# Tile 1's gates in the other accumulator bank, and the sample's queries ahead of the one-hot products

## The chip, the cores and the metric

One core of one Trainium2 chip runs the whole program. The metric is the device time of one execution in microseconds (us). Each kernel is executed several times; the median is quoted with the lowest and the highest.

## What is computed

One layer of a streaming encoder, for two groups of requests that share the weights: a prompt of 256 frames (two tiles of 128 rows) and eight running streams with 16 new frames each (one more tile of 128 rows). All is 32-bit float.

```
h    = RMSNorm(x);  proj = h @ w_in        # queries, keys, values of two branches, an indexer, 4 x 512 gate columns
oA   = attention over the top-k keys that the indexer picks (branch A)
oB   = attention over a band of keys with a learned bias    (branch B)
x    = x + (sigmoid(gA) * (oA @ w_br_a) + sigmoid(gB) * (oB @ w_br_b)) @ w_out
h2   = RMSNorm(x)
q    = h2 @ w_pq;  for each of 8 heads the 16 best of 16384 experts, g = softmax of their scores
x    = x + sum over the 128 picked experts e of  g_e * gelu(u[e] . h2) * v[e]
```

## The kernel before

**Tiles and lanes.** Tile 0 is lane `first` (A in the code), tile 1 lane `second` (B), the streams' tile lane `sample` (C). Tile 0 goes through the layer alone. After that GpSimd (POOL) gathers rows of `u` with indirect DMAs, one row for each of 128 tokens (512 KB) at a time, into a ring of six, and VectorE (DVE) takes one dot product per gathered row (L1735): 128 for tile 0, 128 for tile 1, 128 for the sample, and then 128 rows of `v` for the sample (L1740). For tiles 0 and 1 the sum over `v` isn't gathered: the weights of the experts are laid out as a dense matrix by one-hot products (`dense_weights`), and TensorE (PE) multiplies it with all of `v`, which streams in as 128 blocks (L1345, 1024 matmuls).

**Places.** All other work of tiles 1 and 2 is woven into this stream of rows. A *place* is four gathered rows. Every engine runs its own list of generators; each generator yields the place of its next step, and an engine goes through the places in halves and at each of them through its generators in a fixed order. So a place only sets the order of an engine's instructions; it is not a clock. VectorE alone is tied to the rows, since it uses two of them per half place; the other engines are tied to it by semaphores. Tile 0's rows are places 0 to 32, tile 1's 32 to 64, the sample's 64 to 96, the rows of `v` 96 to 128. The places of tile 1's steps stand in `SECOND_AT`, of the sample's in `SAMPLE_AT`, of its router queries in `QUERY`, of the routing (choice of experts on VectorE) in `ROUTE`.

**Tile 1's gates.** Four blocks of 512 gate columns, each sixteen matmuls (L1067, `gates`), copied out through a sigmoid by ScalarE (ACT, L782, `gate_copies`). The weights of a block are 2 MB; SyncE (SP) loads them (L464) into two ring slots in turn, so that block 2 can be loaded once block 0 has been used, block 3 once block 1 has. Between the gates PE runs tile 1's attention: head transposes (L1019), scores (L1142), and for each of four pairs of heads a transpose of the probabilities and a product with the values (L1180). ScalarE's exponentials for the softmax are L831, VectorE's part of it L1558 to L1567. VectorE clears `qm` (L1491) for the sample's indexer after tile 1's last gate block, since `qm` lies on tile 1's transposed input. `select` (L1509 to L1526) is VectorE's choice of the 64 best index scores.

**The sample's end and queries.** `x1_added` (L1594) adds the output projection (L1264), then come scale and norm (L1598), the transposes, and the router queries: per quarter two halves of 32 small matmuls (L1293), which ScalarE copies out half a place later (L888), and then eight scores (L1302).

**One-hot products of tile 0.** 32 groups from place 44 on. For each VectorE compares (L1714), ScalarE makes two operands of it (L978, L985), PE multiplies (L1330) and ScalarE puts the result away (L957). The operands are double-buffered. Tile 1's 32 groups follow at place 64.5 and are made on ScalarE and VectorE (L982, L989, L1722). In PE's list `dense_weights(0)` stands ahead of `queries(C)`.

Of the kernel before, what the change touches and what calls it, by code (L numbers as in the profile page):

```python
# [73 lines left out]
class Lane:  # L74


    def __init__(self, name, group, t, hT, qT, kT, keys, values, ikT, iqT, oT, merged, merge_tmp, mergedT, gates, h2T,
# [20 lines left out]
LATE_PROJ = [0.5, 2, 4, 4, 5.5, 7, 8.5]  # L98
LATE_COPY = [p + 1 for p in LATE_PROJ]
LATE_NORM = [p + 1.5 for p in LATE_PROJ]  # L100
SECOND_AT = dict(index_heads=5, index=6, heads_a=7, select=7.5, score_a=[8], soft_a=9.5, values_a=[12.5, 13, 13, 13.5],
                 heads_b=11.5, score_b=[12], soft_b=13, values_b=[15.5, 16, 16, 16.5],
                 gates=[10, 13.5, 14, 14.5], gate_copy=[10.5, 13.5, 14.5, 15], branch=[17, 18.5], merge=20, out=[20.5, 22], scale=24, h2=24.5)
SAMPLE_AT = dict(index_heads=5.5, heads_a=12, index=16.5, select=21, score_a=[21.5, 22.5, 23.5, 24], soft_a=26,
                 values_a=[27.5, 28, 28.5, 29.5], heads_b=26.5, score_b=[29.5, 31, 32, 33], soft_b=35.5,
                 values_b=[38, 38.5, 39, 39.5], gates=[33.5, 34.5, 37, 39.5], gate_copy=[36.5, 36.5, 37.5, 40],
                 branch=[42.5, 44], merge=45.5, out=[46.5, 48], scale=49.5, h2=50.5)
AT = dict(first=FIRST_AT, second=SECOND_AT, sample=SAMPLE_AT)


FIRST = -9
QUERY = dict(first=[-8, -4, -3, -2], second=[25, 27, 29, 31], sample=[51, 53, 54, 56.5])


def query_at(lane, n, part, lag=0):
# [4 lines left out]
def route_at(first):  # L120
    return [first + 0.5 * n for n in range(6)]
# [1 line left out]

ROUTE = [[[-7, -7, -5, -5, -3, -3], [-1, -1, 0, 0.5, 1, 1.5]] + [route_at(6), route_at(17)],
         [route_at(m) for m in (27.5, 31, 34.5, 38.5)],
         [route_at(m) for m in (53.5, 57.5, 75, 80)]]


SOFT_ENDS = [24, 48]
# [19 lines left out]
def build(nc, i, o):  # L149

    with ExitStack() as ctx:
# [156 lines left out]
        sumA, sumB = accum[0][:, :], accum[1][:, :]  # L308
# [115 lines left out]
        def to(G, name):  # L424
            return S(f"{G.name}_{name}")
# [298 lines left out]
        def _(act):  # L724
# [48 lines left out]
            def gate_copies(L):  # L773
                for n, at in enumerate(AT[L.name]["gate_copy"]):
                    yield at
                    act.wait_ge(to(L, "gate_done"), n + 1)
                    if L is C and n == 0:
                        act.wait_ge(to(C, "logits_read"), 1)
                        act.wait_ge(S("state_stored"), 16 * 15)
                    bank = {"first": [sumB, sumB, sumA, sumA], "second": [sumA] * 4,  # L780
                            "sample": [sumA, sumB, sumA, sumA]}[L.name][n]
                    act.activation(L.gates[:, n * 512:n * 512 + 512], bank, ACT.Sigmoid).then_inc(to(L, "gate_copied"), 1)  # L782

# [224 lines left out]
        def _(pe):  # L1008
# [41 lines left out]
            def gates(L):  # L1050
                for n, at in enumerate(AT[L.name]["gates"]):
                    yield at
                    if L is A:
                        bank = [sumB, sumB, sumA, sumA][n]
                        pe.wait_ge(*[(to(GF, "group_copied"), 6), (to(A, "gate_copied"), 1), (to(A, "attended"), 1),
                                     (to(A, "gate_copied"), 3)][n])
                    elif L is B:
                        bank = sumA
                        pe.wait_ge(*[(to(GL, "group_copied"), 13), (to(B, "attended"), 1), (to(B, "gate_copied"), 2),
                                     (to(B, "gate_copied"), 3)][n])  # L1060
                    else:
                        bank = [sumA, sumB, sumA, sumA][n]
                        pe.wait_ge(*[(to(B, "router_copied"), 4), (to(C, "attended"), 1), (to(C, "gate_copied"), 1),
                                     (to(C, "gate_copied"), 3)][n])
                    weights_wait(pe, L.name, f"gate{n}")
                    for c in range(DC):
                        ins = pe.matmul(bank, L.hT[:, c, :], slot_weights(L.name, f"gate{n}")[:, c, :],  # L1067
                                        start=c == 0, stop=c == DC - 1)
                    ins.then_inc(to(L, "gate_done"), 1)
# [83 lines left out]
            def values(L, br):  # L1153
# [3 lines left out]
                if L is A:  # L1157
                    pe.wait_ge(*[(to(GF, "group_copied"), 7), (to(A, "gate_copied"), 2)][br])
                elif L is B:
                    pe.wait_ge(to(B, "gate_copied"), [1, 4][br])  # L1160
                else:
                    pe.wait_ge(*[(to(GL, "group_copied"), 14), (to(C, "gate_copied"), 2)][br])
                for hp in range(PAIRS):
                    yield AT[L.name]["values_" + "ab"[br]][hp]

# [140 lines left out]
            def dense_weights(t):  # L1306
# [11 lines left out]
                for g in range(TGROUPS):  # L1318
# [10 lines left out]
                    for j in range(TOKENS):  # L1329
# [2 lines left out]
                    ins.then_inc(S("built"), 1)  # L1332

            between = [laid(x) for x in (queries(A), project(GL, LATE_PROJ), attention(B), gates(B), finish(B),
                                         attention(C), gates(C), finish(C), queries(B), dense_weights(0), queries(C),
                                         dense_weights(1))]
            start_laid(between)
            for m in range(2 * TILES * STEPS):
# [26 lines left out]
        def _(v):  # L1365
# [204 lines left out]
            def finish(L):  # L1570
# [17 lines left out]
                if L is C:  # L1588
                    v.wait_ge(S(f"x_in{SAMPLE}"), 32)
                for n in range(2):  # L1590
                    yield at["out"][n] + 1
                    v.wait_ge(to(L, "out_done"), n + 1)
                    part = x1[:, L.tile, n * 512:n * 512 + 512]
                    step(v.tensor_tensor(part, L.out_banks[n], part, ALU.add), name + "_x1_added")  # L1594
# [200 lines left out]
```

## Time and profile before

| what | us |
|---|---|
| median of 3 runs (lowest, highest) | 1328.63 (1326.47, 1329.54) |
| span of the profiled execution, first to last instruction | 1322.6 |
| median of the runs less this span | 6.0 |
| PE, DVE, POOL, ACT busy in the span | 1087.9, 961.1, 651.1, 307.8 |
| PE busy in L1345 | 440.1 |
| moved by DMA over the span | 460.63 MB, 348 GB/s |

The profile is of one execution. Of that execution the page gives the span and no other time, so sums are made against the span, and the 6.0 us to the median of the runs are kept as they are. Times of single rows count from the span's start. A busy PE is not PE at its peak, since its matmuls are pipelined and their ends modelled. "PEclk" is the granted clock as a share of 2.4 GHz: 1.00 is 2.4 GHz and 0.50 is 1.2 GHz.

### The profile page before, as it was taken

The numbers are of one execution on the slowest core, as the hardware profiler recorded it, in microseconds if no ns is written. First come the engines' busy times: TensorE is split into PE (matmuls) and PEld (weight loads), VectorE is DVE, ScalarE is ACT, GpSimd is POOL, SyncE is SP. The second block draws the span as 40 slices with busy tenths as digits, with TensorE's granted clock in tenths as the row PEclk, the third lists the DMA queues.
The fourth block names the chain that finished last, engine by engine and source line by source line (L and its number), as shares of the span: only waits on it lengthen the run. The fifth ranks groups of instructions, "written<-read, shape, count | busy, mean of one in ns | idle before, by whom it ended". The sixth has DMA issues, their size and how long they took to land.

```text
span 1322.6 us, 12992 instructions
## 1 busy us (share of the span) xinstructions
PE 1087.9 (82%) x4321; PEld 728.7 (55%) x4321; DVE 961.1 (73%) x2083; ACT 307.8 (23%) x844; POOL 651.1 (49%) x570
## 2 busy tenths in 40 slices
PE   6988899896686668685667636699999999999997
PEld 3444683444243567342456625566666666666664
DVE  2731288898589798996888789988956566666666
ACT  2240222223211123120544648940000000000000
POOL 1210047466545665466664576566544444444443
PEclk9999899995798789878778856789999999999999
DMA  8996479869989999999998788789999999999998
GB/s 326 325 371 241 156 291 376 329 222 394 366 310 334 385 362 383 383 391 385 356 355 294 256 308 278 232 297 409 407 405 409 409 409 409 410 409 409 409 408 324
DMA packets 167347, 460.63 MB, mean 348 GB/s; under 512 B 14912, under 2 KB 36848, under 8 KB 167024
## 3 DMA queue, kind: packets, MB, share of 16 engines
q0 software_dynamic: 74784, 271.66, 54.4%
q1 hardware_dynamic: 92496, 188.14, 38.4%
q8 instruction: 34, 0.56, 0.2%
q14 instruction: 33, 0.27, 0.1%
HBM read 453.41 MB, written 6.34 MB: 348 GB/s over the span
## 4 chain that ended last, share of the span: by engine, by line
DMA 36%; PE 26%; DVE 20%; ACT 8%; POOL 5%; issue 5%; SPq 1%; DVEq 0%; ACTq 0%
DMA rows_ring<-in_peer_v,expert 17%; DMA rows_ring<-in_peer_u,expert 13%; DVE rows_ring L1735 8%; POOL rows_ring L706 4%; PE wide L1293 4%; PE accumA L1046 3%; PE accumB L1046 3%; DMA ring<-in_w_in 3%; DVE x L1740 3%; PE accumA L1067 2%; ACT hot L982 2%; DMA arena<-in_w_in 2%; ACT arena L739 1%; DMA bias_rows<-arena 1%; ACT hot L989 1%
## 5 line engine op out<-in xcount | busy, mean ns | idle before, releaser
L706 POOL DMA_INDIRECT rows_ring<-in_peer_u,expert x384 | 485.5, 1264 | 373.2 <-DVE dots L1735 272.1
L1735 DVE CUSTOM_DVE_ANT_0 rows_ring<-rows_ring,arena 128x1024 f32<-128x1024 f32 x384 | 458.7, 1223 | 90.6 <-DMA rows_ring<-in_peer_u,expert 87.6
L1345 PE MATMUL wide<-ring,arena 128*128 128x512 f32 x1024 | 440.1, 592 | 0.7 <-issue 0.7
L1345 PEld LDWEIGHTS wide<-ring,arena 128*128 128x128 f32 x1024 | 302.2, 295 | 138.1 <-issue 1.5
L1740 DVE SCALAR_TENSOR_TENSOR x<-rows_ring,dots,x 128x1024 f32<-128x1024 f32 x128 | 164.4, 1285 | 93.6 <-DMA rows_ring<-in_peer_v,expert 93.0
L706 POOL DMA_INDIRECT rows_ring<-in_peer_v,expert x128 | 122.2, 955 | 141.9 <-DVE x L1740 132.1
L1019 PE MATMUL transB<-ident,arena 128*128 128x128 f32 x165 | 31.4, 318 | 25.0 <-ACT arena L739 13.8
L1330 PE MATMUL transA<-arena,hot 128*128 128x128 f32 x128 | 24.7, 353 | 30.5 <-issue 28.8
L739 ACT ACTIVATE arena<-transB 128x512 f32<-128x512 f32 (+2 forms) x44 | 24.7, 564 | 101.9 <-PE transB L1019 99.5
L1330 PE MATMUL accumA<-arena,hot 128*128 128x128 f32 x128 | 23.4, 340 | 28.8 <-issue 27.1
L1019 PE MATMUL transA<-ident,arena 128*128 128x128 f32 x94 | 20.7, 353 | 31.2 <-DVE arena L1372 8.1
L1046 PE MATMUL accumA<-ring,arena 128*128 128x512 f32 (+1 forms) x96 | 40.2, 576 | 4.3 <-DMA ring<-in_w_in 3.2
L985 ACT ACTIVATE arena<-arena,turned 128x128 f32<-128x128 bf16 x128 | 41.5, 399 | 0.0
L1293 PE MATMUL wide<-arena 128*128 128x128 f32 x320 | 39.9, 289 | 0.8 <-ACT arena L739 0.8
L982 ACT ACTIVATE hot<-iota,turned 128x128 f32<-128x128 f32 x128 | 40.5, 390 | 0.0
L621 POOL TENSOR_SCALAR ssx<-ssx 128x1 f32<-128x1 f32 x6 | 3.1, 511 | 75.6 <-ACT rows_ring L727 67.4
L1293 PEld LDWEIGHTS wide<-arena 128*128 128x128 f32 x320 | 39.4, 206 | 1.1 <-issue 1.1
L1330 PEld LDWEIGHTS transA<-arena,hot 128*128 128x128 f32 x128 | 21.5, 253 | 33.6 <-issue 33.4
L1019 PEld LDWEIGHTS transB<-ident,arena 128*128 128x128 f32 x165 | 21.4, 160 | 33.3 <-ACT arena L739 17.7
L1330 PEld LDWEIGHTS accumA<-arena,hot 128*128 128x128 f32 x128 | 20.6, 243 | 32.6 <-issue 32.6
L1722 DVE TENSOR_SCALAR gain<-iota,turned 128x128 f32<-128x128 f32 x128 | 35.6, 363 | 3.3 <-PE accumA L1330 3.3
L1330 PE MATMUL transA<-gain,hot 128*128 128x128 f32 x128 | 27.2, 379 | 12.3 <-ACT hot L989 11.4
(303 smaller groups left out, 1434.7 us busy)
## 6 DMA issues: line engine op xcount, KB each, us to landing
ring<-in_peer_v SPq DMA_DIRECT2D x128, 512.0 KB, 6.8
arena<-in_w_in SPq DMA_DIRECT2D x15, 2048.0 KB, 15.9
ring<-in_w_in SPq DMA_DIRECT2D x9, 2048.0 KB, 16.8
arena<-in_w_pq SPq DMA_DIRECT2D x7, 2048.0 KB, 13.3
ring<-in_w_pq SPq DMA_DIRECT2D x5, 2048.0 KB, 15.7
arena<-in_w_out SPq DMA_DIRECT2D x4, 2048.0 KB, 10.6
arena<-in_w_br_a SPq DMA_DIRECT2D x3, 2048.0 KB, 16.6
ring<-in_w_br_b SPq DMA_DIRECT2D x3, 2048.0 KB, 9.1
```

What stands on the lines that cost most here:

```text
L706: pool.indirect_dma_start(rowbuf[:, n % ROWS, :], None, u_rows if n < U_ROWS else v_rows, index).then_inc(S(f"rows{n % ROWS}"), 16)
L739: ins = act.activation(dst, src, ACT.Copy)
L982: act.activation(hot2[:, n % 2, j * P:j * P + P], iota[:, :], ACT.Abs, bias=turned[:, 1, tok:tok + 1]).then_inc(S("apart"), 1)
L985: ins = act.activation(hot1[0][:, g % 2, j * P:j * P + P], both[:, g % 2, 0, :, j], ACT.Copy, scale=turned[:, 2, tok:tok + 1])
L1019: ins = pe.transpose(L.trans[n % count][:, m * P:m * P + P], src, ident[:, :])
L1046: ins = pe.matmul(accum[u % 2][:, 0:GROUPS[g][2]], L.hT[:, c, :], slot_weights(G.name, name)[:, c, :], start=c == 0, stop=c == DC - 1)
L1293: ins = pe.matmul(L.query_banks[k % 2][:, 0:P], slot_weights(L.name, f"pq{q}")[:, c, k * P:k * P + P], L.h2T[:, c, :], start=c == 0, stop= ...
L1330: ins = pe.matmul(built[(g + 1) % 2][:, j * P:j * P + P], hot2[:, n % 2, j * P:j * P + P], hot1[t][:, n % 2, j * P:j * P + P], start=True, ...
L1345: return pe.matmul(wide[:, 2 * t + half, :], dense[t][:, :, b], vblock[:, b % VBLOCKS, half * 512:half * 512 + 512], start=b == 0, stop=b ...
L1722: ins = v.tensor_scalar(hot1[t][:, n % 2, j * P:j * P + P], iota[:, :], turned[:, 0, tok:tok + 1], turned[:, 2, tok:tok + 1], ALU.is_equal ...
L1735: v.tensor_tensor_reduce(row, row, h2[:, t, :], 1.0, 0.0, ALU.mult, ALU.add, dots[:, t, k:k + 1]).then_inc(S("row_used"), 1)
L1740: v.scalar_tensor_tensor(out=x1[:, SAMPLE, :], in0=row, scalar=dots[:, SAMPLE, k:k + 1], in1=x1[:, SAMPLE, :], op0=ALU.mult, op1=ALU.add). ...
```

## The change

Four things. Tile 1's gate blocks 1 to 3 accumulate in bank `sumB`, not in `sumA` which the products with the values use, so block 1 waits for the end of the late projection and not for the first branch of attention; the places of blocks 1 and 2 and of their copies move ahead (blocks at 12 and 13.5, copies at 12.5 and 14). Tile 1's `values_b` and the sample's `values_a` wait for what the new banks need. The selection of tile 1 moves from place 7.5 to 8, and VectorE's addition of the sample's output projection from 1 to 1.5 places behind the matmuls. The sample's scale, norm, queries and routing move half a place to a place back, and in PE's list its queries stand ahead of the one-hot products of tile 0.

```diff
-SECOND_AT = dict(index_heads=5, index=6, heads_a=7, select=7.5, ...
+SECOND_AT = dict(index_heads=5, index=6, heads_a=7, select=8, ...
-                 gates=[10, 13.5, 14, 14.5], gate_copy=[10.5, 13.5, 14.5, 15], ...
+                 gates=[10, 12, 13.5, 14.5], gate_copy=[10.5, 12.5, 14, 15], ...
...
-                 branch=[42.5, 44], merge=45.5, out=[46.5, 48], scale=49.5, h2=50.5)
+                 branch=[42.5, 44], merge=45.5, out=[46.5, 48], scale=50, h2=51.5)
...
-QUERY = dict(first=[-8, -4, -3, -2], second=[25, 27, 29, 31], sample=[51, 53, 54, 56.5])
+QUERY = dict(first=[-8, -4, -3, -2], second=[25, 27, 29, 31], sample=[52, 54, 55, 57])
...
-         [route_at(m) for m in (53.5, 57.5, 75, 80)]]
+         [route_at(m) for m in (54.5, 58, 75, 80)]]
...
-                    bank = {"first": [sumB, sumB, sumA, sumA], "second": [sumA] * 4,
+                    bank = {"first": [sumB, sumB, sumA, sumA], "second": [sumA, sumB, sumB, sumB],
...
-                        bank = sumA
-                        pe.wait_ge(*[(to(GL, "group_copied"), 13), (to(B, "attended"), 1), (to(B, "gate_copied"), 2),
+                        bank = [sumA, sumB, sumB, sumB][n]
+                        pe.wait_ge(*[(to(GL, "group_copied"), 13), (to(GL, "group_copied"), 14), (to(B, "gate_copied"), 2),
                                      (to(B, "gate_copied"), 3)][n])
...
                 elif L is B:
-                    pe.wait_ge(to(B, "gate_copied"), [1, 4][br])
+                    pe.wait_ge(*[(to(B, "gate_copied"), 1), (to(B, "attended"), 1)][br])
                 else:
-                    pe.wait_ge(*[(to(GL, "group_copied"), 14), (to(C, "gate_copied"), 2)][br])
+                    pe.wait_ge(*[(to(B, "gate_copied"), 4), (to(C, "gate_copied"), 2)][br])
...
-                                         attention(C), gates(C), finish(C), queries(B), dense_weights(0), queries(C),
+                                         attention(C), gates(C), finish(C), queries(B), queries(C), dense_weights(0),
                                          dense_weights(1))]
...
-                    yield at["out"][n] + 1
+                    yield at["out"][n] + (1.5 if L is C else 1)
                     v.wait_ge(to(L, "out_done"), n + 1)
```

## Rows read from the trace of the kernel before

**Rows 1.** Busy us (and instructions) per engine, PEclk, DMA share, GB/s by stretch

```profile
360.00:378.00 18.00, 14.52 (x97) 7.64 (x96) 10.65 (x26) 4.87 (x7) 6.05 (x4) 0.94 0.72 243
378.00:402.00 24.00, 15.98 (x141) 8.35 (x139) 23.21 (x73) 0.23 (x1) 12.57 (x11) 0.95 1.01 377
...
795.00:873.00 78.00, 53.82 (x259) 46.01 (x259) 74.26 (x199) 74.35 (x197) 47.72 (x37) 0.71 0.76 248
873.00:1313.00 440.00, 439.37 (x1023) 302.20 (x1024) 296.99 (x448) 6.80 (x10) 218.96 (x215) 1.00 1.02 405
```

**Rows 2.** Timeline of DVE, 246 to 404: start, us, instruction, [idle before, releaser]

```profile
265.02 0.35 DVE L1509 TENSOR_SCALAR arena<-arena 128x256 f32<-128x256 f32 x1 [4.69 <-ACT arena L868]
...
325.20 2.48 DVE L1558 SCALAR_TENSOR_TENSOR arena<-wide,arena 128x1024 f32<-128x1024 f32 x2 [0.97 <-PE transA L1019]
...
342.68 0.20 DVE L1566 RECIPROCAL rowinv<-rowsum 128x8 f32<-128x8 f32 x1 [1.99 <-ACT arena L831]
...
367.25 1.98 DVE L1491 MEMSET arena<- 128x2304 f32 x1 [15.87 <-PE accumA L1067]
```

**Rows 3.** Timeline of PE, 293 to 384

```profile
305.33 1.12 PE L1019 MATMUL transA<-ident,arena 128*128 128x128 f32 x4 [4.58 <-DVE arena L1447]
...
327.61 9.04 PE L1067 MATMUL accumA<-ring,arena 128*128 128x512 f32 x16 [0.71 <-ACT arena L845]
...
356.88 9.75 PE L1067 MATMUL accumA<-ring,arena 128*128 128x512 f32 x16 [12.40 <-DMA ring<-in_w_in]
...
369.27 0.66 PE L1019 MATMUL transA<-ident,arena 128*128 128x128 f32 x4
...
371.21 0.66 PE L1019 MATMUL transA<-ident,arena 128*128 128x128 f32 x4
```

**Rows 4.** Timeline of SP: the loads of gate blocks 1, 2 and 3

```profile
293.92 0.37 SPq L464 DMA_DIRECT2D ring<-in_w_in  x1
...
306.34 7.20 SPq L464 DMA_DIRECT2D arena<-in_w_in  x1
336.69 0.37 SPq L464 DMA_DIRECT2D ring<-in_w_in  x1
```

**Rows 5.** Line 464 in stretches 293:295, 306:314, 336:338: from issue to landing

```profile
DMA to landing us min/median/max: 15.0/15.0/15.0
...
DMA to landing us min/median/max: 28.1/28.1/28.1
...
DMA to landing us min/median/max: 20.1/20.1/20.1
```

**Rows 6.** Timeline of ACT, 296 to 378

```profile
336.69 0.60 ACT L782 ACTIVATE arena<-accumA 128x512 f32<-128x512 f32 x1 [9.13 <-PE accumA L1067]
...
338.60 0.51 ACT L831 ACTIVATE arena<-arena,rowmax 128x256 f32<-128x256 f32 x1
```

**Rows 7.** DMA queues, 300 to 336: packets, MB, time of 16 engines

```profile
q0 software_dynamic: 2765, 9.96, 70.7%
q1 hardware_dynamic: 3635, 4.17, 33.2%
```

**Rows 8.** DVE groups, 640 to 765: count, busy us, mean ns, idle before, releaser

```profile
L1735 DVE CUSTOM_DVE_ANT_0 rows_ring<-rows_ring,arena 128x1024 f32<-128x1024 f32 x53 | 62.9, 1220 | 4.5 <-DMA rows_ring<-in_peer_u,expert 4.4
L1714 DVE TENSOR_TENSOR arena<-arena 128x1024 bf16<-128x1024 bf16 x24 | 16.6, 691 | 12.5 <-ACT arena L985 12.2
...
L1594 DVE TENSOR_TENSOR x<-wide,x 128x512 f32<-128x512 f32 x2 | 1.4, 692 | 6.3 <-PE wide L1264 6.3
```

**Rows 9.** Timelines of ACT and PE, one turn of 689 to 700

```profile
689.59 0.66 ACT L978 ACTIVATE hot<-arena 128x512 f32<-128x512 bf16 x1
...
696.43 0.65 ACT L978 ACTIVATE hot<-arena 128x512 f32<-128x512 bf16 x1
...
691.52 1.13 PE L1330 MATMUL transA<-arena,hot 128*128 128x128 f32 x8 [2.14 <-issue]
692.49 3.74 PE L1293 MATMUL wide<-arena 128*128 128x128 f32 x32
```

More of the change, by code:

```diff
@@ L100 @@
 LATE_NORM = [p + 1.5 for p in LATE_PROJ]
-SECOND_AT = dict(index_heads=5, index=6, heads_a=7, select=7.5, score_a=[8], soft_a=9.5, values_a=[12.5, 13, 13, 13.5],
+SECOND_AT = dict(index_heads=5, index=6, heads_a=7, select=8, score_a=[8], soft_a=9.5, values_a=[12.5, 13, 13, 13.5],
                  heads_b=11.5, score_b=[12], soft_b=13, values_b=[15.5, 16, 16, 16.5],
-                 gates=[10, 13.5, 14, 14.5], gate_copy=[10.5, 13.5, 14.5, 15], branch=[17, 18.5], merge=20, out=[20.5, 22], scale=24, h2=24.5)
+                 gates=[10, 12, 13.5, 14.5], gate_copy=[10.5, 12.5, 14, 15], branch=[17, 18.5], merge=20, out=[20.5, 22], scale=24, h2=24.5)
 SAMPLE_AT = dict(index_heads=5.5, heads_a=12, index=16.5, select=21, score_a=[21.5, 22.5, 23.5, 24], soft_a=26,
```

## The prediction

> **What bounds the kernel now.** I read the busy times by stretch first, from the end backwards. In the last 440 us PE is busy for 439.37, at the full clock of 2.4 GHz, and the DMA engines move 405 GB/s [rows 1]. So the dense products with `v` and the streams of rows and blocks are both at their limit there, and nothing of the change lies there. The end moves by as much as the start of that stretch does. Ahead of it, from 795 to 873, ScalarE is busy for 74.35 of 78 us with tile 1's one-hot operands, which start at place 64 [rows 1]. That stretch is also fixed in length. What counts is therefore when place 64 is reached, and places are counted by VectorE. So the second view is VectorE's timeline and its idle times, and there are four of size: 4.69 us ahead of tile 1's selection, 15.87 us ahead of the clearing of `qm` [rows 2], 6.3 us ahead of the two additions of the sample's output projection, and 12.2 us ahead of the one-hot compares, in four pieces, the longest 6.3 us by the chain of waits [rows 8]. Each has its edit here.
>
> The longest, read back: VectorE waits at 351.4 for gate block 3, whose matmuls start at 356.88 after PE has stood for 12.40 us waiting for their weights [rows 2, 3]. The load was issued at 336.69, the moment that block 1 had been used [rows 3, 4], and landed 20.1 us later [rows 5]. Block 1 had been late because it had to wait for the first branch's products to leave `sumA`, and started at 327.61 [rows 3], although its own weights, issued at 293.92, had landed 15.0 us later, at 308.9 [rows 4, 5]. During this stall the row stream dries up too: from 360 to 378 the DMA engines move 243 GB/s [rows 1].
>
> **Tile 1's gates.** Block 1 now stands at place 12, behind the scores of the second branch and ahead of the sample's head transposes and of `values_a`. Nothing is added: 64 gate matmuls before, 64 after; four copies, four loads. What counts is order.
>
> *Selection.* VectorE takes two more rows (1.22 us each [rows 8]) and that place's routing steps before it waits for the index scores. The gain is at least 2.4 us and at most the wait, 4.69 [rows 2]; I take 4, because the routing steps come ahead as well. It reaches PE as well: PE stood for 4.58 us until 305.33 for tile 1's head keys from VectorE [rows 3], and SP issues block 2's weights behind the same event, at 306.34 [rows 4]. So the heads start at about 301 and block 2's load at about 302.3.
>
> *Block 1.* The transposes and scores that follow the heads end by about 308 even at half the clock, so PE now waits for the weights until 308.9. With the 9.04 us of the block before [rows 3] it ends at 318.0 instead of 336.65. Queued behind it on PE are the sample's head transposes and `values_a`. A turn of transpose, copy and product takes 1.94 us at the full clock (369.27 to 371.21 [rows 3]); with about 2 us for the sample's heads, the last probability transpose ends at 318.0 + 2 + 3 x 1.94 + 0.7 = 326.5. VectorE's second softmax (L1558) waits for that transpose, so it starts at 326.8, not at 325.20 [rows 2]. This is the new wait of the change, and it costs VectorE about 1.6 us against before; at half the clock it would be 4.
>
> *Exponentials.* Before, they started at 338.60, behind the copy of block 1 at 336.69 in ScalarE's list [rows 6], and VectorE then waited 1.99 us for them [rows 2]. The copy is now ahead of them, and this wait goes. From L1558 to the wait for block 3 VectorE took 325.20 to 351.38; without the 1.99 that is 24.2 us, so it arrives at 326.8 + 24.2 = 351.0.
>
> *Block 3.* Its load is issued at 318.0, but block 2's is still ahead of it in SP's queue: 302.3 + 28.1 [rows 5] = 330.4. From 300 to 336 the weights and caches got 4.17 MB in 36 us beside the gathers [rows 7], so 2.10 MB take 18.1 us: 348.5. If instead it takes the 20.1 us from issue to landing of before, it lands at 338.1. I take 347.5, near the first, since gathers compete in this stretch. Matmuls of 9.75 us [rows 3] end at 357.2, and VectorE clears `qm` at 357.4 instead of 367.25: **a gain of 10 us**. Bounds: landing at 338.1 leaves VectorE's own arrival at 351.0 as the limit (16); two landings of 28.1 us one behind the other end at 368 (0). ScalarE's extra reordering and the new waits of `values_b` and of the sample's `values_a` cost nothing: what they wait for is done some 20 us or more earlier.
>
> Here the Trainium skill speaks against the edit: "DMA: Bandwidth & Descriptors", section on queues, rings and completion order, has each DMA engine go round the queues that hold work, packet by packet. The rows show 33.2% of the engines' time for SP's queue against 70.7% for the gathers [rows 7], not half each. By an even share block 3 would land some 6 us earlier than I take, and the gain would be near 16 for PE, but with the gathers slowed it would be paid back in rows. The sum here goes by the measured shares.
>
> Behind the stall VectorE is busy for 23.21 of 24 us from 378 to 402, with the DMA at 377 of 405 GB/s [rows 1]: 7% in hand for rows that are now not prefetched during a stall. I take no further loss, and 4 us as the bound.
>
> **The sample's output and queries.** *Additions.* With one compare (0.69) and two rows (2.44) ahead of it [rows 8], the first addition hides 3.1 us of its wait and the second all of its 1.1, together 4.2 of 6.3. But rows arrive only just in time here (4.4 us of waiting for them in the stretch [rows 8]), and a shorter stall prefetches less. I take **2.5**, bounds 0 and 4.2. Scale, norm, transposes and GpSimd's row scale move with them and keep their distances: nothing, and about a row's 1.2 us if one of them comes to stand bare.
>
> *Queries ahead of products.* Before, it is a loop over one half place: ScalarE's operands (L978 at 689.59), PE's product (691.52, 1.13 us), then the half quarter of queries (692.49, 3.74 us), whose copy stands ahead of the next operands in ScalarE's list, which start at 696.43 [rows 9]: 6.84 us a turn, while VectorE needs 3.1 for two rows and a compare. With the queries first, they run on PE while ScalarE makes the operands of that place: a turn is 1.13 + 3.74 = 4.9 on PE and about 3 on ScalarE. The operands' double buffer takes up the rest in places that also hold routing steps (5 us or more a half place on VectorE); in the plain ones some 2 of the 12.2 us stay. Two more I leave to rows that must now come faster. **Gain 8**; bounds 4 (the loop only gets shorter by the overlap in one quarter of four) and 12.2. The queries themselves come a place later, and the routing too; the sample's first row is needed at place 64 less the ring's six, 62.5, and its routing now ends at 57: over five places of cover.
>
> **Sum.** 10 + 2.5 + 8 = 20.5. Span 1322.6 - 20.5 = 1302.1, and with the 6.0 us by which the runs' median lies above the span, **1308.1 us**, 1.5% under 1328.63. Less than 0.2%, 2.7 us, can't be told from no change here.
>
> **Rivals.** *Transfers take the first gain.* The 10 us go back as waits for rows and weights, because the stretch is full but for the hole from 360 to 378; only the sample's 10.5 us stay: 1318. For it: the shares of [rows 7]; against: that hole holds (405 - 243) / 405 x 18 = 7.2 us of unused transfer time, and there was more during the selection's wait. *The sample's waits move, not go.* ScalarE then waits for queries whose products stand behind them, or VectorE for rows; only 10 us stay: 1318.6. For it: compares still need operands two turns back; against: the turn gets shorter on PE by more than VectorE needs. *Nothing reaches place 64*, some later stall takes both: 1328. Against it: from place 20 on I find no wait on VectorE of over 3.7 us that doesn't belong to the change. *Slower.* Block 1 stands on PE ahead of `values_a` with its weights not there. If they land at time L, `qm` can't be cleared before L + 9.04 + 8.5 + 0.3 + 24.2 = L + 42. It costs as much as the old stall from L = 325 on, and beats the sample's 10.5 us too from 336: 43 us after the issue. The longest landing of the three was 28.1 [rows 5], so this needs far worse crowding; at 340 it would be 1333.
>
> **Chances.** Forecast 0.55, transfers 0.16, sample's waits 0.17, nothing 0.06, slower 0.06. Faster 0.88, same 0.06, slower 0.06. The range runs from both upper bounds nearly met (16 + 2.5 + 10 gives 1300; 1298 with a little more) to the two one-sided rivals with 2 us of loss: 1298 to 1320.
>
> **What would show it.** In the profile after: the selection without its 4.69 us wait; PE's gap before 305 gone and one of 1 to 3 us before block 1, which writes `accumB`; block 3's load issued near 318 and VectorE's wait for its matmuls down from 15.87 to about 6; VectorE's wait at L1558 up; the four waits for L985 down from 12.2 to about 2, the additions' from 6.3 to about 2; the 440 us at the end as long as before. It would be wrong if block 3's weights still landed near 356, or if waits for rows (L1735) between places 12 and 20 or 48 and 60 grew by as much as the others fell.

## The result

| | kernel before | changed kernel |
|---|---|---|
| first measurement: median (lowest, highest) of 9 runs each | 1329.54 (1324.3, 1338.02) | 1315.95 (1303.98, 1322.57) |
| ratio, with its 95% interval | | 0.989 (0.985 to 0.993) |
| second measurement, later: 27 and 12 runs | 1326.73 (1319.05, 1335.79) | 1315.88 (1305.67, 1323.23) |
| ratio, with its 95% interval | | 0.9915 (0.989 to 0.994) |
| span of the profiled execution | 1322.6 | 1307.5 |

The change makes the kernel faster by about 1%: 10.9 to 13.6 us between the medians, where 20.5 were forecast. The time lies in the range and some 8 us above the forecast. Single executions of either kernel spread over 14 to 19 us, so a single profile shows what happened in it, and not the typical case. This matters below: the profile of the changed kernel (an execution of 1309.25 us) is one of its faster ones.

**Stretches of the changed kernel.** The columns are those of [rows 1]; its place 64 comes at about 775.

```profile
360.00:378.00 18.00, 12.58 (x92) 6.56 (x93) 16.64 (x63) 1.88 (x2) 8.43 (x7) 0.88 1.04 367
378.00:402.00 24.00, 19.15 (x108) 9.52 (x107) 23.20 (x51) 3.19 (x4) 14.79 (x11) 0.81 1.04 390
780.00:858.00 78.00, 53.45 (x257) 45.79 (x258) 74.92 (x205) 74.53 (x195) 48.03 (x37) 0.72 0.76 246
858.00:1298.00 440.00, 439.94 (x1021) 301.32 (x1020) 294.59 (x442) 5.36 (x9) 230.00 (x213) 1.00 1.02 404
```

The last two lines are those of before, moved: 74.5 us of ScalarE, then 440 us of products at 404 GB/s. The hole from 360 to 378 is filled, 367 GB/s for 243.

**VectorE's timeline**, the same instructions as in [rows 2]:

```profile
266.96 0.35 DVE L1509 TENSOR_SCALAR arena<-arena 128x256 f32<-128x256 f32 x1 [1.06 <-ACT arena L868]
...
325.82 2.48 DVE L1558 SCALAR_TENSOR_TENSOR arena<-wide,arena 128x1024 f32<-128x1024 f32 x2 [5.65 <-PE transA L1019]
343.46 0.20 DVE L1566 RECIPROCAL rowinv<-rowsum 128x8 f32<-128x8 f32 x1
352.94 1.98 DVE L1491 MEMSET arena<- 128x2304 f32 x1 [0.99 <-PE accumB L1067]
```

The selection waits 1.06 us for 4.69, the exponentials' 1.99 are gone, and `qm` is cleared at 352.94 for 367.25, with a wait of 0.99 for 15.87. In its place stands 5.65 us at L1558.

**PE's timeline**, where [rows 3] were:

```profile
302.53 0.60 PE L1019 MATMUL transA<-ident,arena 128*128 128x128 f32 x4
...
310.53 7.11 PE L1067 MATMUL accumB<-ring,arena 128*128 128x512 f32 x16 [3.23 <-DMA ring<-in_w_in]
...
325.06 0.66 PE L1019 MATMUL transA<-ident,arena 128*128 128x128 f32 x4
335.33 9.17 PE L1067 MATMUL accumB<-arena 128*128 128x512 f32 x16 [8.26 <-DMA arena<-in_w_in]
345.19 7.13 PE L1067 MATMUL accumB<-ring,arena 128*128 128x512 f32 x16 [0.69 <-ACT arena L782]
```

**SP's timeline**, as in [rows 4]:

```profile
295.86 0.37 SPq L464 DMA_DIRECT2D ring<-in_w_in  x1
302.26 4.70 SPq L524 DMA_DIRECT2D arena<-in_cache_a_k  x2
307.01 10.04 SPq L464 DMA_DIRECT2D arena<-in_w_in  x1
317.67 4.68 SPq L464 DMA_DIRECT2D ring<-in_w_in  x1
```

Block 1 starts at 310.53 and ends at 317.64, where 318.0 was forecast; its weights landed 14.7 us after their issue (310.53 less 295.86). Block 2's load is issued at 307.01 and not at 302.3, since two cache loads stand ahead of it, and PE waits 8.26 us for it. Block 3's load is issued at 317.67, and at 345.19 block 3 no longer waits for weights but for ScalarE's copy of block 2.

**VectorE's groups around the sample's end and queries**, 620 to 775 us, the stretch that answers to [rows 8]:

```profile
L1735 DVE CUSTOM_DVE_ANT_0 rows_ring<-rows_ring,arena 128x1024 f32<-128x1024 f32 x76 | 90.9, 1222 | 12.3 <-DMA rows_ring<-in_peer_u,expert 11.9
L1714 DVE TENSOR_TENSOR arena<-arena 128x1024 bf16<-128x1024 bf16 x31 | 21.5, 693 | 4.5 <-ACT arena L985 4.1
...
L1594 DVE TENSOR_TENSOR x<-wide,x 128x512 f32<-128x512 f32 x2 | 1.4, 691 | 0.9 <-PE wide L1264 0.9
```

The wait for L985 falls from 12.2 to 4.1, the additions' from 6.3 to 0.9; the waits for rows are 11.9 in this longer stretch. And a wait that the profile of the kernel before does not have stands at place 36, where VectorE's softmax of the sample's second branch waits for the scores from PE, and PE for a key cache (the profile names no releaser for L1558, but PE's last scores end at 536.06):

```profile
536.17 2.48 DVE L1558 SCALAR_TENSOR_TENSOR arena<-wide,arena 128x1024 f32<-128x1024 f32 x2 [4.48 <-issue]
```

```profile
528.24 1.11 PE L1019 MATMUL transB<-ident,arena 128*128 128x128 f32 x4 [13.66 <-DMA arena<-in_cache_b_k]
```

**One table for all kernels.** Place m is reached when VectorE starts row 4m (L1735 or L1740 on its timeline). Each number is from one profiled execution, and all but those of the last column are less the kernel before's own profile. The second column is how far place 20 moved beyond place 0; the third and fourth what was lost (+) or gained (-) from place 34 to 36 and from 47 to 64; the fifth the last row's move beyond place 0's. The sixth is the sum of VectorE's waits from 250 to 410 us (29.6 before).

| kernel | to 20 | 34 to 36 | 47 to 64 | last row | waits 250:410 |
|---|---|---|---|---|---|
| the change, first profile | -14.2 | +4.9 | -8.8 | -16.7 | 15.8 |
| the change, second profile | -4.3 | +5.0 | -9.8 | -9.7 | 25.6 |
| tile 1's gates alone | -10.5 | +7.0 | +4.3 | +1.0 | 19.5 |
| the selection alone | -0.4 | +1.0 | +5.1 | +4.1 | 29.6 |
| the sample's part alone | -2.7 | +6.5 | -10.0 | -3.6 | 28.2 |
| key cache 7 first | -3.2 | +0.4 | -9.0 | -10.5 | 27.1 |
| blocks at the old places | -4.1 | +1.1 | -10.0 | -15.4 | 25.7 |
| key caches later | -7.8 | +1.0 | -8.5 | -11.6 | 21.6 |
| both loads moved | -3.5 | +0.7 | -10.8 | -10.3 | 25.1 |
| selection back | -9.2 | +5.2 | -10.4 | -12.6 | 19.5 |
| key caches last, cache 7 first | -5.6 | +0.8 | -9.2 | -11.8 | 24.3 |
| both moved, selection back | -7.3 | +0.4 | -8.0 | -13.8 | 21.6 |

PE's order alone (below) has no row, since its profiled execution was a slow one (1329.25 us, where the median is 1317.17). The two kernels whose sample is untouched lose 4.3 and 5.1 us between 47 and 64, so the execution profiled before was quick there. It may have been at place 36 too: the sample's part alone changes nothing ahead of place 44 and yet loses 6.5 us there.

### The profile page after: what moved, and what is told of

Its sections match the earlier page's. It is cut to its first block, busy times and chain, and to the rows that moved or that the text cites. A ratio compares the mean times of both kernels' runs of the same rounds, so it can differ in the third digit from the quotient of the medians.

```text
span 1307.5 us, 12992 instructions
## 1 busy us (share of the span) xinstructions
PE 1080.9 (83%) x4321; PEld 724.4 (55%) x4321; DVE 961.8 (74%) x2083; ACT 307.7 (24%) x844; POOL 670.4 (51%) x570
## 4 chain that ended last, share of the span: by engine, by line
DMA 40%; DVE 20%; PE 19%; ACT 7%; POOL 5%; issue 4%; SPq 4%; DVEq 0%; ACTq 0%; POOLq 0%
DMA rows_ring<-in_peer_v,expert 16%; DMA rows_ring<-in_peer_u,expert 12%; DVE rows_ring L1735 8%; POOL rows_ring L706 5%; DMA arena<-in_w_in 4%; PE wide L1293 3%; DVE x L1740 3%; PE accumB L1067 2%; DMA ring<-in_w_in 2%; ACT hot L982 2%; DMA arena<-in_cache_b_k 2%; PE accumB L1046 2%; SPq L492 2%; DMA arena<-in_w_out 2%; PE accumA L1046 2%
## 5 line engine op out<-in xcount | busy, mean ns | idle before, releaser
L706 POOL DMA_INDIRECT rows_ring<-in_peer_u,expert x384 | 499.8, 1302 | 343.8 <-DVE dots L1735 239.9
L1735 DVE CUSTOM_DVE_ANT_0 rows_ring<-rows_ring,arena 128x1024 f32<-128x1024 f32 x384 | 459.2, 1224 | 99.1 <-DMA rows_ring<-in_peer_u,expert 96.0
L1740 DVE SCALAR_TENSOR_TENSOR x<-rows_ring,dots,x 128x1024 f32<-128x1024 f32 x128 | 164.4, 1285 | 94.1 <-DMA rows_ring<-in_peer_v,expert 93.5
L706 POOL DMA_INDIRECT rows_ring<-in_peer_v,expert x128 | 127.2, 993 | 137.4 <-DVE x L1740 126.6
L1019 PE MATMUL transB<-ident,arena 128*128 128x128 f32 x165 | 31.2, 317 | 31.6 <-ACT arena L739 13.8
L1330 PE MATMUL transA<-arena,hot 128*128 128x128 f32 x128 | 24.2, 349 | 25.6 <-issue 24.0
L1330 PE MATMUL accumA<-arena,hot 128*128 128x128 f32 x128 | 24.1, 348 | 24.2 <-issue 22.6
L985 ACT ACTIVATE arena<-arena,turned 128x128 f32<-128x128 bf16 x128 | 41.5, 397 | 0.0
L1330 PE MATMUL accumA<-gain,hot 128*128 128x128 f32 x128 | 27.6, 383 | 14.4 <-ACT hot L989 14.4
L1046 PE MATMUL accumA<-arena 128*128 128x512 f32 x80 | 35.3, 594 | 2.7 <-ACT accumA L770 1.9
## 6 DMA issues: line engine op xcount, KB each, us to landing
arena<-in_w_in SPq DMA_DIRECT2D x15, 2048.0 KB, 15.9
arena<-in_w_pq SPq DMA_DIRECT2D x7, 2048.0 KB, 13.6
```

Source lines behind the costliest of these rows:

```text
L706: pool.indirect_dma_start(rowbuf[:, n % ROWS, :], None, u_rows if n < U_ROWS else v_rows, index).then_inc(S(f"rows{n % ROWS}"), 16)
L985: ins = act.activation(hot1[0][:, g % 2, j * P:j * P + P], both[:, g % 2, 0, :, j], ACT.Copy, scale=turned[:, 2, tok:tok + 1])
L1019: ins = pe.transpose(L.trans[n % count][:, m * P:m * P + P], src, ident[:, :])
L1046: ins = pe.matmul(accum[u % 2][:, 0:GROUPS[g][2]], L.hT[:, c, :], slot_weights(G.name, name)[:, c, :], start=c == 0, stop=c == DC - 1)
L1330: ins = pe.matmul(built[(g + 1) % 2][:, j * P:j * P + P], hot2[:, n % 2, j * P:j * P + P], hot1[t][:, n % 2, j * P:j * P + P], start=True, ...
L1735: v.tensor_tensor_reduce(row, row, h2[:, t, :], 1.0, 0.0, ALU.mult, ALU.add, dots[:, t, k:k + 1]).then_inc(S("row_used"), 1)
```

## The experiments

**Tile 1's gates alone**, on the kernel before.

```diff
-                 gates=[10, 13.5, 14, 14.5], gate_copy=[10.5, 13.5, 14.5, 15], branch=[17, 18.5], ...
+                 gates=[10, 12, 13.5, 14.5], gate_copy=[10.5, 12.5, 14, 15], branch=[17, 18.5], ...
...
-                        bank = sumA
+                        bank = [sumA, sumB, sumB, sumB][n]
```

With it go the copies' bank and the three new waits of the change.

> Only tile 1's gates on the kernel before: bank, places and waits of blocks 1 to 3; the selection stays at 7.5 and the sample is untouched. Theory: the gates alone pay about 9 to 10 us by place 20 (the 13.9 us of the whole first part less the 4 us of the selection), and about 4 to 5 of them are given back at places 34 to 36, where the sample's last key cache (number 7) lands behind its gate block 0; end 4 to 6 us earlier than before, a ratio near 0.996. Rival 1, the selection carries the first part: under 4 us at place 20 and nothing at the end, 1.000. Rival 2, nothing is given back at the cache: 9 to 10 us at the end, 0.993.

Median 1322.42 (12 runs) against 1324.42, ratio 0.996 (0.993 to 0.999). The ratio with its interval is not the quotient of the two medians, which is 0.9985 here: between the medians lie 2.0 us, by the ratio it is 5.3. In the profile 10.5 us are gained by place 20 and 7.0 lost again at place 36, and 4.3 more from place 47 to 64. The main theory holds by the ratio, and the first rival falls: the gates pay without the selection, but little.

**The selection alone**, on the kernel before.

```diff
-SECOND_AT = dict(index_heads=5, index=6, heads_a=7, select=7.5, ...
+SECOND_AT = dict(index_heads=5, index=6, heads_a=7, select=8, ...
```

> Only tile 1's selection at place 8 for 7.5 on the kernel before. Theory: its wait of 4.69 us goes, but gate block 3 still has its weights some 20 us after block 1, which starts only when the first branch's products have left the bank; about 2 to 4 us at place 20, 0 to 3 at the end, a ratio of 0.998 to 1.000. Rival: the selection was what held the stretch, since heads and block 2's load hang on it: 10 us or more at place 20, and 0.993 or lower.

Median 1326.95, ratio 1.0008 (0.998 to 1.004). The selection's wait falls to 1.5 us, and the wait before `qm` is 20.3 for 15.9: nothing is gained by place 20 and nothing at the end. Its 4 us were another 4 us of the wait behind it.

**The sample's part alone**, on the kernel before: besides these lines the scale, the norm and the routing, as in the change.

```diff
-second=[25, 27, 29, 31], sample=[51, 53, 54, 56.5])
+second=[25, 27, 29, 31], sample=[52, 54, 55, 57])
...
-                    yield at["out"][n] + 1
+                    yield at["out"][n] + (1.5 if L is C else 1)
...
-queries(B), dense_weights(0), queries(C),
+queries(B), queries(C), dense_weights(0),
```

> Only the sample's part on the kernel before: additions at 1.5, scale, norm, queries and routing later, queries ahead of the one-hot products in PE's list. Theory: 3 to 5 us between places 47 and 52 and about 9 more to place 60, of which some 3 come back as waits for rows up to place 64: 8 to 11 us at the end, a ratio of 0.992 to 0.994. Rival, the sample's gain in the whole change was only there because rows had been fetched ahead by an earlier arrival: under 5 us at the end, 0.997 or more.

Median 1312.6, ratio 0.990 (0.987 to 0.993), 12.8 us. VectorE's wait for L985 is 4.0 us in this stretch, the additions' 3.4. The rival falls: this part needs nothing of the other. The profiled execution, 1322.34 us, is one of this kernel's slowest. Of VectorE's waits in it from 500 to 560 us this is the longest (us, times, longest), the one at place 36, though up to place 44 this kernel has the instructions of the kernel before in the same order:

```profile
DVE arena L1558 <- issue: 5.9, 1, 5.9
```

So that wait doesn't need a gain ahead of it.

**PE's order alone**, on the kernel before, all places as there.

```diff
-queries(B), dense_weights(0), queries(C),
+queries(B), queries(C), dense_weights(0),
```

> Only the order of PE's list on the kernel before: the sample's queries ahead of the one-hot products, at the places of before. Theory: the loop over one half place goes by the order alone, so the four waits of VectorE for L985 fall from 12.2 us to under 4 and place 64 comes 5 to 8 us earlier, while the additions' wait of 6.3 us stays; a ratio of 0.994 to 0.996. Rival, the places carry it: the waits for L985 stay above 8 us and the ratio is 0.998 or more.

Median 1317.17, ratio 0.992 (0.989 to 0.995), some 10 us. More than expected, and the greater part of the sample's 12.8. In its profile VectorE doesn't wait for L985 at all and the additions' wait is 5.9 us, as the theory has it.

**The change once more**, with no edit.

> The whole change as it is, once more, beside the two versions that start from it. A ratio near 0.989 to the kernel before as in its first measurement. If the loss at places 34 to 36 is a race of transfers and no fixed cost, its profile shows another loss there than the 4.9 us of the first profile (0 to 7 us); a fixed cost would show 4 to 6 again.

Ratio 0.9915 (0.989 to 0.994). Place 36 costs 5.0 us again, as a fixed cost would. What was not expected stands earlier:

```profile
DVE rows_ring L1735 <- DMA rows_ring<-in_peer_u,expert: 12.5, 12, 1.9
DVE arena L1558 <- PE transA L1019: 11.4, 1, 11.4
DVE arena L1509 <- ACT arena L868: 1.3, 1, 1.3
DVE arena L1491 <- issue: 0.4, 1, 0.4
```

These are VectorE's waits from 250 to 410 us: us, times, longest. The same view of its first profile has 8.1, 5.6, 1.1 and 1.0. The cause is on PE, where block 1's weights were late:

```profile
315.48 9.21 PE L1067 MATMUL accumB<-ring,arena 128*128 128x512 f32 x16 [5.66 <-DMA ring<-in_w_in]
```

```profile
DMA to landing us min/median/max: 17.0/17.0/17.0
```

Block 1's weights landed 17.0 us after their issue and not 14.7; PE stood longer (5.66 us for 3.23) and then ran the block in 9.21 us for 7.11; the transposes behind it came that much later, and L1558 started at 332.88 for 325.82. `qm` was cleared at 362.44, only 4.8 us ahead of [rows 2].

**Key cache 7 first**, on the change.

```diff
             cache_load("k", 6)
+            cache_load("k", 7)
             weights("sample", "gate0")
-            cache_load("k", 7)
```

> The whole change, and in SP's list the sample's key cache 7 is loaded ahead of its gate block 0. Theory: cache 7 is issued near 497 instead of 501.7 and has no 2 MB of weights beside it, so it lands 8 us or more earlier; PE's stand of 13.66 us before its transposes falls below 6, the 4.48 us wait of VectorE at L1558 goes, and the end is 4 to 5 us earlier than in the change as it is: span near 1303, a ratio near 0.985 to the kernel before. Rival, the stretch is short of transfer time as a whole: cache 7 comes earlier but rows or gate block 0 come as much later, and the end is within 1 us of the change as it is, a ratio of 0.989.

Median 1312.97 (6 runs) against 1324.42, ratio 0.989 (0.984 to 0.993). SP's and VectorE's timelines:

```profile
503.94 6.58 SPq L524 DMA_DIRECT2D arena<-in_cache_b_k  x2
510.56 5.41 SPq L464 DMA_DIRECT2D arena<-in_w_in  x1
```

```profile
542.79 2.48 DVE L1558 SCALAR_TENSOR_TENSOR arena<-wide,arena 128x1024 f32<-128x1024 f32 x2
```

The wait is gone, as in all four kernels with this order (0.4 to 0.8 us from place 34 to 36; without it 1.0 to 7.0). At the end of this execution it doesn't show; block 1's weights were late again, 17.8 us, and L1558 waited 11.3 us. So the place is settled, its worth at the end is not.

**Blocks at the old places**, with the new bank and the new waits.

```diff
-                 gates=[10, 12, 13.5, 14.5], gate_copy=[10.5, 12.5, 14, 15]
+                 gates=[10, 13.5, 14, 14.5], gate_copy=[10.5, 13.5, 14.5, 15]
```

> The whole change, but blocks 1 and 2 and their copies at the places of before (13.5 and 14, copies 13.5 and 14.5): block 1 in the new bank and with the new waits, behind the four turns of the first branch on PE. Theory 1, the bank is what freed block 1 and its early place only costs VectorE's wait at L1558: that wait of 5.6 us goes, block 1 runs from about 316 to 323 and block 3's weights land within 3 us of 344, since block 2's are ahead of them in the queue; the end is within 2 us of the change as it is, or earlier. Theory 2, the early place is what pays: block 3's weights land as much later as their load is issued (5 us or more), VectorE waits for block 3 that much longer at L1491, and the end is 3 to 6 us later than the change.

Median 1314.1 (10 runs) against 1326.73, ratio 0.993 (0.990 to 0.996). VectorE's waits from 250 to 410:

```profile
DVE arena L1491 <- PE accumB L1067: 18.3, 1, 18.3
DVE rows_ring L1735 <- DMA rows_ring<-in_peer_u,expert: 6.7, 8, 2.1
DVE arena L1509 <- ACT arena L868: 0.7, 1, 0.7
```

Both theories have half of it. L1558 no longer waits, but the old stall before `qm` is back at 18.3 us. The sum, 25.7, is as large as the change's in its second profile: the early place trades one wait for the other, and the profiles show it ahead only where the weights came early. The end is theory 1's: the median is 1.8 us under the change's 1315.88 on the same chip, so the early places are not seen to pay.

**Key caches later**, on the change.

```diff
+            for name in ("gate2", "gate3"):
+                weights("second", name)
             sp.wait_ge(to(GL, "heads_ready"), 4)
             cache_load("k", 0)
             cache_load("k", 1)
-            for name in ("gate2", "gate3", "br_a", "br_b"):
+            for name in ("br_a", "br_b"):
                 weights("second", name)
```

So the two blocks' loads no longer stand behind SP's wait for the heads (`heads_ready`) either.

> The whole change, and in SP's list the sample's first two key caches stand behind tile 1's gate blocks 2 and 3, ahead of the branch weights, for ahead of them. Theory: what late weights cost VectorE between places 12 and 17 goes: block 1's weights land by 310, block 2's near 325 instead of 335, PE's gap of 8.26 us before block 2 falls below 2, and the wait at L1491 is gone; 2 to 4 us at place 20 and at the end, a ratio near 0.986. Rival, the stretch from 300 to 370 is full (384 to 410 GB/s): the weights that come earlier are paid back in waits for rows, and the end is within 1 us of the change.

Median 1309.94 against the change's 1315.88 and before's 1326.73 on the same chip; ratio 0.9885 (0.986 to 0.991) to before. All six runs lie between 1307.68 and 1312.13. PE's timeline (two lines are added, so L1069 is L1067 of the change):

```profile
309.28 7.11 PE L1069 MATMUL accumB<-ring,arena 128*128 128x512 f32 x16 [1.49 <-DMA ring<-in_w_in]
325.75 7.13 PE L1069 MATMUL accumB<-arena 128*128 128x512 f32 x16
337.10 8.80 PE L1069 MATMUL accumB<-ring,arena 128*128 128x512 f32 x16 [4.22 <-DMA ring<-in_w_in]
```

Block 1's weights landed in 12.8 us and block 2's were there by 325.75. The theory's steps are seen in this execution; that the end follows is likely (6 us between the medians), but the two intervals overlap.

**Selection back**, on the change.

```diff
-SECOND_AT = dict(index_heads=5, index=6, heads_a=7, select=8, ...
+SECOND_AT = dict(index_heads=5, index=6, heads_a=7, select=7.5, ...
```

> The whole change without the selection's move: it stands at 7.5 again. Theory: the selection's move brings the head keys forward and with them the two cache loads, which then follow block 1's load by 4 to 6 us (11 us with the gates alone) and delay its landing; with the selection at 7.5 they follow by 10 to 12 us, block 1 lands 15 us after its issue, VectorE's wait at L1558 is 6 us or less, and though the selection waits for some 5 us the end is no later than the change's, a ratio of 0.987 to 0.991. Rival, the selection is worth the 4 us of the prediction: 3 to 5 us slower than the change, 0.994.

Median 1315.2 (12 runs) against 1325.43, ratio 0.992 (0.988 to 0.995): no slower than the change. The selection waits 5.1 us, L1558 3.6, and the sum of the waits is 19.5, as with the gates alone.

**Both loads moved**: the two edits of SP's list above together.

> The whole change with both loads moved in SP's list: the sample's first two key caches behind tile 1's gate blocks 2 and 3, and key cache 7 ahead of the sample's gate block 0. Theory, two collisions of transfers that don't touch each other: the first move gives the 6 us that it gave alone (1309.9 against 1315.9), the second takes the 4 to 5 us wait at L1558 near place 36 as well, so a median of 1305 to 1307, a ratio of 0.984 to 0.986. Rival, what is not lost at one place is lost at the next, since the stretch from 300 to 560 is full: no more than the first move alone, 0.988 to 0.990.

Median 1309.9 (6 runs), ratio 0.987 (0.982 to 0.992). Place 36 costs 0.7 us. But block 1's weights were late, from issue to landing, with no cache load beside them (block 2's load follows them, as in key caches later):

```profile
DMA to landing us min/median/max: 18.1/18.1/18.1
```

VectorE then waited 10.1 us at its softmax. So the cache loads are not what makes block 1 late, and the reason that I gave for the two runs ahead (key caches later, selection back) falls.

**Key caches last, cache 7 first**, from both loads moved.

```diff
-            for name in ("gate2", "gate3"):
-                weights("second", name)
-            sp.wait_ge(to(GL, "heads_ready"), 4)
-            cache_load("k", 0)
-            cache_load("k", 1)
-            for name in ("br_a", "br_b"):
+            for name in ("gate2", "gate3", "br_a", "br_b"):
                 weights("second", name)
 
             sp.wait_ge(to(B, "logits_read"), 2)
+            cache_load("k", 0)
+            cache_load("k", 1)
             load_bias(bias[:, 1], P, 127, "sample_bias_in")
```

> As the version with both loads moved, but the two key caches stand behind the branch weights too, ahead of the sample's bias. Theory: 2 MB less in the full stretch from 316 to 345, so block 3's weights land earlier, PE's gap before block 3 (4.2 us with the caches behind block 3) goes, and the waits for rows between 300 and 370 fall by up to 3 us; a ratio of 0.982 to 0.985. Rival: VectorE's own work from L1558 on is what ends there, block 3 is early enough already, and the caches only collide with the branch weights and the bias instead; the ratio of the version with both loads moved, within 0.002.

Median 1308.46 (6 runs, 1297.57 to 1314.24), ratio 0.985 (0.979 to 0.990). The fastest kernel here by ratio, but the interval overlaps that of both loads moved and the change's. In its profile, of the slowest of the six runs, the waits from 250 to 410 hardly fall against both loads moved (24.3 for 25.1), as the rival has it.

**Both loads moved, selection back**: the edits of SP's list, and `select=7.5`.

> The version with both loads moved (key caches 0 and 1 behind tile 1's gate blocks 2 and 3, key cache 7 ahead of the sample's gate block 0), and the selection at 7.5 again. Theory, formed after the version with both loads moved still waited 10 us at L1558 with block 1's weights 18.3 us after their issue and no cache load beside them: what delays those weights is the gathers of rows, since with the selection at 8 VectorE no longer waits for it and uses rows just while they load; with the selection at 7.5 they land within 15 to 16 us, the wait at L1558 is under 6 us, and the 4.5 us that the selection waits are no loss. Then place 20 comes 8 us or more earlier (less the shift at place 0), nothing is lost at places 34 to 36, and the median is 1302 to 1307, a ratio of 0.981 to 0.985. Rival, block 1's landing has nothing to do with the selection: a wait of 10 to 11 us at L1558 as in the last version and besides the selection's 4 to 5; 1310 or more, 0.987 to 0.991.

Median 1313.04 (6 runs) against 1329.86, ratio 0.989 (0.986 to 0.992).

```profile
DVE rows_ring L1737 <- DMA rows_ring<-in_peer_u,expert: 11.9, 10, 3.1
DVE arena L1511 <- ACT arena L870: 4.7, 1, 4.7
DVE arena L1560 <- PE transA L1021: 4.6, 1, 4.6
DVE arena L1493 <- issue: 0.4, 1, 0.4
```

The local half of the theory holds (4.6 us at the softmax, L1560 here; place 20 7.3 us earlier; 0.4 lost at place 36), the end is the rival's. So, in one execution of each, the selection at 7.5 goes with a softmax's wait of 4.6 for 10.1 beside the same loads, and with 4.7 of its own for 2.1. Block 1's weights landed in 14.1 us.

## Why the prediction was right, and where it missed

*The frame held.* The last 440 us and the 74.5 us of ScalarE ahead of them kept their length, so the end moved with place 64: in all twelve profiles of changed kernels the last row's move is within 4 us of place 64's.

*The sample's part was right, and somewhat low.* 10.5 us were forecast (8 and 2.5); alone it measures 12.8, with an interval of about 9 to 17. The order on PE is the greater part, as forecast. The waits for L985 left 4.1 us where 2 were forecast, the additions 0.9.

*What is missing is in the 10 us of tile 1's gates.* Alone they are worth 2.0 to 5.3 us at the end, and the ratios can't tell the whole change (0.989 and 0.9915) from the sample's part alone (0.990). The result, 1315.95, lies nearer to the 1318 and 1318.6 of the one-sided rivals than to the 1308.1 forecast; the range holds it because it was drawn out to those rivals.

*Tile 1's gates: the step that failed.* "This is the new wait of the change, and it costs VectorE about 1.6 us against before; at half the clock it would be 4." L1558 was to start at 326.8, where it had started at 325.20. In the first profile it started at 325.82, after a wait of 5.6 us (VectorE came there earlier), in the second at 332.88, after 11.4. I had worked it out from one landing of 15.0 us [rows 5], as if block 1's weights always took that. In the nine profiles in which block 1 stands at place 12, they took 12.8, 14.1, 14.7, 15.0, 15.7, 17.0, 17.8, 18.0 and 18.1 us. What is late is paid on VectorE, since L1558 stands behind block 1 and four transposes: in the second profile block 1 started 4.95 us later than in the first and took 2.1 longer, and L1558 started 7.06 later. From L1558 to the clearing of `qm`, the wait just before it left out, VectorE then took 26.1 and 29.1 us for the 24.2 of the sum, with waits for rows of 3.2 and 6.2 where the kernel before had 0.9. The rival "slower" had this mechanism, with its threshold far off (a landing at 325 or later). So the 10 us at `qm` came out as 14.3 in one execution of the change and 4.8 in the other, and as 8.9 on the mean of the nine profiles against the 367.25 of before. The size was near on the mean, but it isn't fixed, and much of it is not seen at the end.

*The selection's 4 us are worth nothing alone*, and with the gates place 20 does no better with it (14.2, 4.3) than without (10.5, 9.2). The nine profiles show what it trades. In the three with the selection at 7.5 it waited 4.7 to 5.2 us, block 1's weights took 14.1 to 15.7 and L1558 waited 3.6 to 4.6. In five of the six with it at 8 it waited 1.1 to 2.1, the weights took 14.7 to 18.1, and L1558 waited 5.6 to 11.4. In the sixth (key caches later) it waited 5.7 us all the same, and there the weights took 12.8 and L1558 waited 1.4: that landing can't be credited to the cache loads.

*"I take no further loss, and 4 us as the bound."* Also missed: 4.9 and 5.0 us go at place 36, further on than I looked, for key cache 7. But it is not shown that this is the gain given back. From its issue to PE's transposes key cache 7 took 23.2 us in the kernel before (512.98 to 536.14) and 26.4 in the change (501.88 to 528.24). In the eight profiles of changed kernels that have this order of loads, the change's two among them, it took 25.9 to 28.0. Two of these, the selection alone and the sample's part alone, issued it no earlier than the kernel before, at 513.85 and 516.74, and still took 25.9 and 26.5. So the profile of before was a quick one here. The rival "transfers take the first gain" may be part of the answer, and so may this spread.

*The 6.0 us "by which the runs' median lies above the span"* were mostly chance: the changed kernel's profiled execution took 1309.25 us with a span of 1307.5, so only 1.75 us lie around a span, and the execution profiled before was a quick one. A sum made against one execution should carry that spread, some 1% here.

*Arbitration.* These are the queues while block 1's weights loaded in the kernel with the gates alone (packets, MB, time of 16 engines):

```profile
q0 software_dynamic: 955, 3.52, 62.1%
q1 hardware_dynamic: 1040, 2.10, 36.5%
```

The packets are nearly equal in number; a packet of rows is 3.7 KB on average (3.52 MB by 955) and one of weights 2.0. The Trainium skill, "DMA: Bandwidth & Descriptors", section on queues, rings and completion order, has an engine go round the queues packet by packet. This stretch agrees with that; the prediction's step from it to an even share of time was wrong. Equal numbers are not the rule of this case: in the landing of 12.8 us they are 703 and 1186.

*Open.* Why block 1's weights land early in some executions was not settled. GpSimd's queue moved 2.57 MB beside them in the landing of 12.8 us, 2.99 in 14.7, 3.52 in 15.0, 4.05 in 17.0, 4.39 in 17.8 and 4.27 in 18.1, which is about 200 GB/s in the first two and 232 to 247 in the others. That fits rows that crowd the weights out, but all but the 15.0 hold two stores of 0.25 MB as well, and holding the gathers back was not tried. Nor is it settled where the gates' gain goes between place 20 and the end, or whether key cache 7 is worth its 4 to 5 us there.

## What to carry to other kernels

Work pulled ahead of a critical step must have its inputs there in the bad case: take the spread of a transfer's landing from several loads of its kind and several executions, not from the one row that the profile has. Where the transfers are near their limit, put the loads in the order in which they are needed: key cache 7 first took the wait at place 36 away in all four kernels that have it. At the end this is likely but not shown: the lowest medians, 1308.46 to 1309.94, belong to kernels with reordered loads, and their intervals overlap the change's. Before a new wait is put down to a change, look for it in a kernel that the change can't have touched there. And judge a gain of under 1% by many runs, since one profile showed 14.2 us and the next 4.3 at the same place.

## What the runs showed of the hardware

In the change and in kernels made from it late data cost PE twice. Block 1 took 7.11 us after a stand of 1.49 or 3.23 us, at a granted clock of 1.00, which is 2.4 GHz, and 9.21 and 8.59 after stands of 5.66 and 6.50, at a mean of 0.77 and 0.83. A stand is not the only way there: in the kernel before block 1 took 9.04 us at 0.79 after a stand of 0.71, behind turns of the attention that had run at 0.50 (317 to 327 us), which is 1.2 GHz. With block 1 ahead of them these turns ran at 1.00 in the change's first profile (318 to 327 us), a turn in 1.94 us for 2.86. And one load of 2 MB, the same in every kernel, took from 12.8 to 18.3 us to land.
